# Two encoder layers on one core: the ends and heads of three stages run in two halves of the tokens

## The chip, the cores and the metric

The kernel runs on one core of a Trainium2 chip. The metric is the device time of one execution in microseconds. Engines are called as in the profile: PE is TensorE (PEld its weight loads), DVE VectorE, ACT ScalarE, POOL GpSimd, SP SyncE.

## The reference

Two layers of a streaming encoder for 512 prompt tokens and 32 sample tokens, width 1024, all in float32. The two groups have their own conditioning vector and share the weights.

```python
for i in range(2):
    sh1, sc1, gt1, sh2, sc2, gt2 = adaln(c, w_ada[i], b_ada[i])
    h = modulate(rms_norm(x, norm_mix[i]), sh1, sc1)        # x/rms * gain * (1 + sc) + sh
    mix = gla_mixer(h) if i == 0 else diff_attention(h)     # w_in, mixer, w_out
    x = x + gt1 * mix
    h = modulate(rms_norm(x, norm_ffn[i]), sh2, sc2)
    up = h @ w_in                                           # 1024 -> 5632, causal conv of width 3
    u, gate = split(conv(up))
    x = x + gt2 * ((silu(gate) * u) @ w_out)                # 2816 -> 1024
```

rms_norm needs the sum of squares over the 1024 features of a token; a token's norm depends on no other token. Between two sub-layers the whole x has to be summed before the first matmul of the next sub-layer. There are four such norms; the first stands at the start of the kernel, and the other three are called stage 1 (after the GLA output projection gout, before the up projection of layer 0), stage 2 (after layer 0's down projection, before the attention's projections dk and dq) and stage 3 (after the attention's output projection doutB, before layer 1's up projection).

## The kernel before, in words

Activations lie transposed: features on the 128 partitions, T = 544 tokens (512 prompt, 32 sample) in the free dimension, 8 tiles of 128 features (KT = 8, index k or m). xT is the residual stream, h_hi and h_lo the modulated norm, split in a high and a low part. A product of float32 values is made of three matmuls on such parts, w_hi h_hi, w_hi h_lo and w_lo h_hi (function three, lines 537 to 539).

Weights are streamed in blocks of 256 output features (list BL). SP loads block n into w_raw[n % 3] once block n-3 is used up; ACT copies it into w_hi[n % 2] (split, line 991) once block n-2 is used up, and DVE makes w_lo[n % 3] (low, line 1402). A block is four units: two output tiles t, each in two halves of 272 tokens. The first half holds prompt tokens only, the second 240 of them and the 32 sample tokens. A unit is one PSUM bank: 24 matmuls (8 k times 3), 12 for the last down part (0, 3, b) of layer 0 (4 k), 6 for a unit of doutB, which has 8 tiles in two halves, 16 units. UNITS is the order in which PE runs them, place_units gives each a bank, and bank_free lets PE wait until the unit that last had the bank is evacuated (U_PREV, U_EVAC). For gout, down and dout the evacuation is DVE's stream_unit (line 1516), which adds gate times product to xT: one operation for a first half, two for a second, because prompt and sample have different gates. For up it is ACT's copies (lines 1242 to 1249), one unit after the other, followed by the bias pass (1251), DVE's convolution (1724, 1725), ACT's silu, DVE's product and so on, tile after tile, in one program order on each engine.

At a stage, before the change: ACT squares the eight tiles of xT (square, line 1004), each after both halves of the tile are evacuated; POOL adds them up in acc (sum_tiles, line 466); PE sums acc and the last square over the partitions with a matrix of ones (column_sums, line 634, in banks 4 and 5); ACT makes the root (Ln and Exp, lines 1018 and 1019). Then, for each k, DVE makes sq = xT * gain * root (scaled, line 1459), ACT h_hi (modulated, line 1032) and DVE h_lo (modulated_lo, line 1466), two operations each: 512 prompt and 32 sample columns. Tile k+1 is scaled before h_lo of tile k. PE runs identity matmuls meanwhile (keep_warm, line 639: 8 before the sums, 20 behind them), and then the first block of the next sub-layer k-major over all its four units (first_block), so that it can begin with tile 0. Both w_hi buffers and the order of splits matter here: norm() makes w_lo of the second next block before the tiles.

In stage 2 the attention's constants (lambda) are made behind the norm on DVE and ACT, and only then ACT evacuates dk's units (lines 1063, 1064). head_sums sums squares over each head on PE into bank 7, for head_norms on ACT.

## Time and profile before

| | us |
|---|---|
| median of 3 runs | 1448.27 |
| lowest, highest | 1446.2, 1449.78 |
| the profiled execution | 1450.13 |
| its span | 1448.3 |

| engine | busy us | share of the span |
|---|---|---|
| PE | 1419.4 | 98% |
| PEld | 1334.9 | 92% |
| DVE | 939.3 | 65% |
| ACT | 644.1 | 44% |
| POOL | 88.3 | 6% |

PE's busy time counts every matmul, the identity matmuls of keep_warm too, and a matmul's duration overlaps its neighbours': 272 columns are shown at about 0.29 us, while such matmuls start 0.13 us apart. The column PEclk of the timelines by stretch is the clock that PE was granted, as a share of 2.4 GHz; 0.50 is 1.2 GHz. A row of a timeline gives the start, the duration, what it is and how many were merged; the bracket at its end is the engine's idle time ahead of it and what ended that. The DMA queues moved 174 MB.

### The profile page before, as it was taken

The page shows a single profiled execution, that of the slowest core. Times are in us where ns is not written, and L with a number is a line of the kernel's source. Part 1 is how long each engine was busy: PE and PEld are TensorE (multiplying, and loading weights), DVE is VectorE, ACT ScalarE, POOL GpSimd, SP SyncE. Part 2 cuts the span into 40 slices and gives each one's busy share as a digit, 9 for nine tenths or more (in the row PEclk, how much of TensorE's full clock was granted, in tenths as well). Part 3 has the DMA queues.
Part 4 walks back from the last instruction along what each step waited for, and adds up shares of the span by engine and source line. Part 5 has one row for each costly group of instructions (what it writes and reads, how often), then busy time and mean ns, then how long its engine had stood idle before and what let it go on. Part 6 is the DMA issues. An engine that isn't in the chain of part 4 may idle for free.

```text
span 1448.3 us, 26742 instructions
## 1 busy us (share of the span) xinstructions
PE 1419.4 (98%) x11192; PEld 1334.9 (92%) x11192; DVE 939.3 (65%) x1511; ACT 644.1 (44%) x1408; POOL 88.3 (6%) x141
## 2 busy tenths in 40 slices
PE   8999999999999999999999999999999999999999
PEld 6888877999999999999988787879899999999999
DVE  4576676567787887978655555465777755455454
ACT  4543343346555254242354555553465552552421
POOL 0000000120000100100300000000200000000000
PEclk9999999999999999999999999999999999999999
DMA  9434334133443643635422122212324313213212
GB/s 382 152 117 142 128 121 134 67 117 107 141 147 111 222 149 110 235 122 166 142 106 89 69 79 81 78 59 77 122 90 144 117 66 108 86 69 105 78 62 106
DMA packets 36388, 174.00 MB, mean 120 GB/s; under 512 B 4107, under 2 KB 6283, under 8 KB 25900
## 3 DMA queue, kind: packets, MB, share of 16 engines
q1 hardware_dynamic: 21356, 118.52, 23.3%
q0 software_dynamic: 14912, 53.78, 10.7%
q8 instruction: 88, 1.44, 0.4%
q14 instruction: 32, 0.26, 0.1%
HBM read 164.37 MB, written 7.91 MB: 119 GB/s over the span
## 4 chain that ended last, share of the span: by engine, by line
PE 65%; DVE 6%; ACT 2%; DMA 2%; issue 2%; POOL 1%; DVEq 0%; POOLq 0%; ACTq 0%
PE ps L537 20%; PE ps L539 19%; PE ps L538 19%; DMA a_raw<-in_ada_r 2%; DVE a_prod L1434 2%; PE ps L890 1%; PE ps L932 1%; DVE w_lo L1402 1%; POOL acc L466 1%; PE ps L844 1%; PE ps L910 1%; ACT w_hi L991 1%; PE ps L575 1%; DVE sq L1459 1%; DVE h_lo L1466 0%
## 5 line engine op out<-in xcount | busy, mean ns | idle before, releaser
L537 PE MATMUL ps<-h_hi,w_hi 128*128 128x272 f32 x2080 | 610.2, 293 | 5.6 <-DVE S_out L1622 2.5
L539 PE MATMUL ps<-h_hi,w_lo 128*128 128x272 f32 x2080 | 604.1, 290 | 0.0
L538 PE MATMUL ps<-h_lo,w_hi 128*128 128x272 f32 x2080 | 600.6, 289 | 0.0
L537 PEld LDWEIGHTS ps<-h_hi,w_hi 128*128 128x128 f32 x2080 | 393.8, 189 | 19.5 <-issue 8.7
L538 PEld LDWEIGHTS ps<-h_lo,w_hi 128*128 128x128 f32 x2080 | 394.3, 190 | 1.2 <-issue 1.2
L539 PEld LDWEIGHTS ps<-h_hi,w_lo 128*128 128x128 f32 x2080 | 393.2, 189 | 0.0
L1402 DVE TENSOR_TENSOR w_lo<-w_raw,w_hi 128x2048 fp32r<-128x2048 f32 (+2 forms) x109 | 226.8, 2081 | 91.5 <-ACT w_hi L991 83.4
L991 ACT CAST w_hi<-w_raw 128x2048 fp32r<-128x2048 f32 (+2 forms) x109 | 188.2, 1727 | 216.5 <-PE ps L539 184.8
L537 PE MATMUL ps<-act_hi,w_hi 128*128 128x272 f32 (+1 forms) x704 | 203.7, 289 | 2.0 <-DVE xT L1516 2.0
L538 PE MATMUL ps<-act_lo,w_hi 128*128 128x272 f32 (+1 forms) x704 | 204.0, 290 | 0.0
L539 PE MATMUL ps<-act_hi,w_lo 128*128 128x272 f32 (+1 forms) x704 | 203.4, 289 | 0.0
L1516 DVE SCALAR_TENSOR_TENSOR xT<-ps,ada,xT 128x272 f32<-128x272 f32 (+2 forms) x264 | 97.0, 402 | 93.3 <-PE ps L539 92.5
L1434 DVE SCALAR_TENSOR_TENSOR a_prod<-a_raw,c_row 128x1025 f32<-128x1025 f32 x112 | 137.0, 1223 | 10.4 <-DMA a_raw<-in_ada_r 9.5
L1724 DVE SCALAR_TENSOR_TENSOR cv<-up,vec,cv 128x546 f32<-128x546 f32 x88 | 69.3, 787 | 102.7 <-ACT cv L1251 102.6
L537 PEld LDWEIGHTS ps<-act_hi,w_hi 128*128 128x128 f32 x704 | 133.0, 189 | 2.6 <-DVE w_lo L1402 1.8
L539 PEld LDWEIGHTS ps<-act_hi,w_lo 128*128 128x128 f32 x704 | 133.3, 189 | 0.0
L538 PEld LDWEIGHTS ps<-act_lo,w_hi 128*128 128x128 f32 x704 | 133.0, 189 | 0.0
L1245 ACT COPY up<-ps 128x240 f32<-128x240 f32 x88 | 31.9, 362 | 114.0 <-PE ps L539 113.1
L1251 ACT ACTIVATE cv<-up,vec 128x546 f32<-128x546 f32 x88 | 74.6, 848 | 2.9
L537 PE MATMUL ps<-w_hi,h_hi 128*128 128x256 f32 x256 | 74.4, 291 | 1.1 <-ACT qk L1049 1.1
L538 PE MATMUL ps<-w_lo,h_hi 128*128 128x256 f32 x256 | 72.4, 283 | 0.0
L539 PE MATMUL ps<-w_hi,h_lo 128*128 128x256 f32 x256 | 71.9, 281 | 0.0
(260 smaller groups left out, 1672.2 us busy)
## 6 DMA issues: line engine op xcount, KB each, us to landing
w_raw<-in_wst SPq DMA_DIRECT2D x73, 1024.0 KB, 4.8
a_raw<-in_ada_r POOLq DMA_DIRECT2D x56, 512.5 KB, 4.4
w_raw<-in_wst SPq DMA_DIRECT2D x28, 768.0 KB, 4.2
a_raw<-in_ada_g POOLq DMA_DIRECT2D x24, 512.0 KB, 3.5
a_pro<-in_ada_w SPq DMA_DIRECT2D x8, 1024.0 KB, 18.1
w_raw<-in_wst SPq DMA_DIRECT2D x8, 512.0 KB, 3.4
xT<-in_xT SPq DMA_DIRECT2D x4, 544.0 KB, 6.6
out<-kT POOLq DMA_DIRECT2D x4, 544.0 KB, 3.0
```

Source lines behind the costliest of these rows:

```text
L466: pool.tensor_tensor(acc[:, :], first, sq[:, m % 2, :], ALU.add).then_inc(acc_ok, 1)
L537: mm(out, lhs_hi, rhs_hi, start=first, stop=False)
L538: mm(out, lhs_hi, rhs_lo, start=False, stop=False)
L539: return mm(out, lhs_lo, rhs_hi, start=False, stop=last)
L575: ins = mm(ps[TS * j:TS * (j + 1), U_BANK[u], 0:BC], x[:, k, :], f32(w[:, k, :]), start=(term == 0 and k < 4), stop=(term == 1 and k >= 4) ...
L991: act.copy(w_hi[:, n % 2, 0:m], w_raw[:, n % 3, 0:m]).then_inc(w_hi_ok, 1)
L1245: act.copy(x[:, 2 + HALF:2 + TP], b1[:, 0:PB])
L1251: A_(cv1[:, t, :], x[:, 0:W], ACT.Identity, scale=conv_c[:, 6 * l, ft:ft + 1], bias=conv_c[:, 6 * l + 3, ft:ft + 1]).then_inc(up_ok, 1)
L1402: TT(w_lo[:, n % 3, 0:m], w_raw[:, n % 3, 0:m], f32(w_hi[:, n % 2, 0:m]), ALU.subtract).then_inc(w_lo_ok, 1)
L1434: STT(out=prod_gla if gla else a_prod[:, :], in0=x, scalar=1.0, in1=c, op0=ALU.mult, op1=ALU.mult, accum_out=ada[:, l, 2 * b + t, grp:grp ...
L1516: ins = STT(out=xT[:, m, c0:c1], in0=src[:, at:at + c1 - c0], scalar=ada[:, l, (gate_row % 6) * KT + m, grp:grp + 1], in1=xT[:, m, c0:c1], ...
L1724: step.then(STT(out=cv1[:, t, :], in0=x[:, 1:W + 1], scalar=w(1), in1=cv1[:, t, :], op0=ALU.mult, op1=ALU.add))
```

## The change

The last two blocks ahead of a norm and the first two behind it become pairs (PAIRS): gout 2 and 3, down (0, 3, 2) and (0, 3, 3), dk 0 and dq 0, up 0 and up 1 of both layers. A pair's eight units run the first halves of all four output tiles, then the second halves. doutB runs its eight first halves and then its eight second halves. The pairs dk/dq and up/up take banks 0, 1, 2, 3, 7, 6, 0, 1 in this order, since 4 and 5 hold the column sums. Each half has its own squares (tiles 4 to 7 in stages 1 and 2, all in stage 3), POOL sums, column sums (stats), root and modulated tiles. Half 0's column sums stand after the pair's fifth unit (after the eleventh of doutB), half 1's inside the next pair after k = 1. The keep_warm matmuls of the three stages are gone. On ACT and DVE the tiles of half 0 stand between the last evacuations, squares and splits, in an order written out by hand that differs by stage. A pair behind a norm (first_pair) runs its first two units of each half k-major, the others unit by unit. In ffn, ACT copies the first halves of both tiles of up 0 at once (head_in), and the split and w_lo of up 2 stand behind the first tile instead of the second. In stage 2 head_sums moves between the last two dq units, and two of its sums use bank 6.

```diff
-KMAJOR = [("qk", 0), ("gout", 0), ("up", 0, 0, 0), ("dk", 0), ("up", 1, 0, 0)]
+KMAJOR = [("qk", 0), ("gout", 0)]
+PAIRS = [(("gout", 2), ("gout", 3)), (("down", 0, 3, 2), ("down", 0, 3, 3)), (("dk", 0), ("dq", 0))]
+PAIRS += [(("up", l, 0, 0), ("up", l, 0, 1)) for l in range(DEPTH)]
+PAIR_OF = {a: b for a, b in PAIRS}
+PAIRED = [x for pair in PAIRS for x in pair]
+PAIR_BANKS = [0, 1, 2, 3, 7, 6, 0, 1]
...
+        UNITS += [(_b, m, half) for half in range(2) for m in range(KT)]
+    elif _name in PAIR_OF:
+        UNITS += [(n, t, half) for half in range(2) for n in (_b, _b + 1) for t in range(2)]
...
+        if BL[n] in PAIRED:
+            at = u - FIRST_U[BN[next(a for a, z in PAIRS if BL[n] in (a, z))]]
+            b = at % 4 if kind in ("gout", "down") else PAIR_BANKS[at]
...
+H_BASE = (0, KT, 2 * KT, 4 * KT, 6 * KT)
+NORM_H = (0, 2 * KT, 4 * KT, 6 * KT)
+XS_BASE = (0, KT, 3 * KT, 5 * KT)
+NORM_PIECES = {w: [(m, None) for m in range(4)] + [(m, half) for half in range(2) for m in range(4, KT)] for w in (1, 2)}
+NORM_PIECES[3] = [(m, half) for half in range(2) for m in range(KT)]
...
+                for m, half in ACC_PIECES[which]:
+                    c = PIECE_COLS[half]
+                    pool.wait_ge(sq_ok, sq_at(which, m, half))
+                    if m == 1 and half != 1:
+                        pool.wait_ge(xs_ok, XS_BASE[which])
                     else:
-                        pool.wait_ge(xs_ok, KT * which)
-                    first = sq[:, 0, :] if m == 1 else acc[:, :]
-                    pool.tensor_tensor(acc[:, :], first, sq[:, m % 2, :], ALU.add).then_inc(acc_ok, 1)
+                        pool.wait_ge(acc_ok, acc_at(which, m, half) - 1)
+                    first = sq[:, 0, c] if m == 1 else acc[:, c]
+                    pool.tensor_tensor(acc[:, c], first, sq[:, m % 2, c], ALU.add).then_inc(acc_ok, 1)
...
-            def stats(which):
-                keep_warm(WARM_SUMS, 7)
-                pe.wait_ge(acc_ok, 6 * which + 7)
-                column_sums(acc, True, False)
-                pe.wait_ge(sq_ok, KT * which + KT)
-                column_sums(sq[:, (KT - 1) % 2, :], False, True).then_inc(sums_ok, 1)
-                keep_warm(WARM_ROOT, 7)
+            def stats(which, half):
+                c = PIECE_COLS[half]
+                pe.wait_ge(acc_ok, acc_at(which, KT - 2, half))
+                mm(ps[:, 4 + half, 0:HALF], ones[:, :], acc[:, c], start=True, stop=False)
+                pe.wait_ge(sq_ok, sq_at(which, KT - 1, half))
+                mm(ps[:, 4 + half, 0:HALF], ones[:, :], sq[:, (KT - 1) % 2, c], start=False, stop=True).then_inc(sums_ok, 1)
+
+            def first_pair(which, name):
+                us = pair_units(name)
+                stage = (0, 2, 3, 4)[which]
+                for half in range(2):
+                    if half == 0:
+                        pe.wait_ge(w_lo_ok, BN[name] + 1)
+                    for u in us[4 * half:4 * half + 2]:
+                        bank_free(u)
+                    for k in range(KT):
+                        pe.wait_ge(h_ok, H_BASE[stage] + KT * half + k + 1)
+                        for u in us[4 * half:4 * half + 2]:
+                            ins = three(*unit_terms(u, k), k == 0, k == KT - 1)
+                            if k == KT - 1:
+                                ins.then_inc(unit_done, 1)
+                        if half == 0 and k == 1:
+                            stats(which, 1)
+                    if half == 0:
+                        units(us[2:4])
+                    elif which == 2:
+                        unit(us[6])
+                        head_sums(0, 0)
+                        unit(us[7])
+                    else:
+                        units(us[6:8])
...
-            for b in range(1, 4):
-                units(block_units(("gout", b)))
-            stats(1)
+            units(block_units(("gout", 1)))
+            us = pair_units(("gout", 2))
+            units(us[0:5])
+            stats(1, 0)
+            units(us[5:8])
...
-            units(block_units(("doutB", 0)))
-            stats(3)
+            units(DOUT_B[0:KT + 3])
+            stats(3, 0)
+            units(DOUT_B[KT + 3:])
...
+            def half_root(which, half):
+                act.wait_ge(sums_ok, sums_at(which, half))
+                c = PIECE_COLS[half]
+                step.then(A_(acc[:, c], ps[:, 4 + half, 0:HALF], ACT.Ln, bias=eps[:, :], scale=1.0 / D))
+                A_(acc[:, c], acc[:, c], ACT.Exp, scale=-0.5).then_inc(rstd_ok, 1)
+
+            def half_modulated(which, half, ks):
+                l, sub = which // 2, which % 2
+                for k in ks:
+                    act.wait_ge(xs_ok, XS_BASE[which] + KT * half + k + 1)
+                    for grp, c in ((0, slice(0, HALF)),) if half == 0 else ((0, slice(HALF, TP)), (1, slice(TP, T))):
+                        ins = A_(h_hi[:, k, c], sq[:, k % 2, c], ACT.Identity, bias=ada[:, l, 3 * sub * KT + k, grp:grp + 1])
+                    ins.then_inc(h_hi_ok, 1)
...
+                n = BN[name + (0,)]
+                square(which, 0)
+                square(which, 1)
+                split(n + 2)
+                ready_root()
+                square(which, 2)
+                square(which, 3)
+                split(n + 3)
+                for m in range(4, KT):
+                    square(which, m, 0)
+                square(which, 4, 1)
+                half_root(which, 0)
+                if which == 1:
+                    half_modulated(which, 0, (0, 1))
+                    square(which, 5, 1)
+                    split(n + 4)
+                    half_modulated(which, 0, (2, 3))
+                    square(which, 6, 1)
+                    half_modulated(which, 0, (4, 5))
+                    square(which, 7, 1)
+                    split(n + 5)
+                    half_modulated(which, 0, (6, 7))
+                else:
+                    half_modulated(which, 0, (0,))
+                    split(n + 4)
+                    square(which, 5, 1)
+                    square(which, 6, 1)
+                    half_modulated(which, 0, (1,))
+                    square(which, 7, 1)
+                    half_modulated(which, 0, (2, 3))
+                    split(n + 5)
+                    half_modulated(which, 0, range(4, KT))
+                half_root(which, 1)
+                half_modulated(which, 1, range(KT))
...
+                            if BL[n] not in PAIR_OF:
+                                head_in(u0, t, l, tile)
+                            elif t == 0:
+                                head_in(u0, 0, l, tile)
+                                head_in(BU[n][2], 1, l, tile)
...
-                            if t == 1:
+                            if t == (0 if BL[n] in PAIR_OF else 1):
...
-            evacuate_all(dq0[0:2])
+            us, dv0 = pair_units(("dk", 0)), block_units(("dv", 0))
+            evacuate_all(us[0:7])
             head_norms(0, 0)
-            evacuate(dq0[2])
+            evacuate(us[7])
...
+                square(3, m, 0)
+            for m in range(4):
+                square(3, m, 1)
+            half_root(3, 0)
+            half_modulated(3, 0, (0,))
+            square(3, 4, 1)
+            square(3, 5, 1)
+            half_modulated(3, 0, (1,))
+            square(3, 6, 1)
+            square(3, 7, 1)
+            half_modulated(3, 0, (2, 3))
             split(BN[("up", 1, 0, 1)])
-            modulate_all(3)
+            half_modulated(3, 0, range(4, KT))
+            half_root(3, 1)
+            half_modulated(3, 1, range(KT))
...
+            def half_tiles(which, half, ks):
+                l, sub = which // 2, which % 2
+                for k in ks:
+                    if k == 0:
+                        dve.wait_ge(rstd_ok, sums_at(which, half))
+                        half_scaled(which, half, 0)
+                    if k + 1 < KT:
+                        half_scaled(which, half, k + 1)
+                    dve.wait_ge(h_hi_ok, NORM_H[which] + KT * half + k + 1)
+                    for grp, c in ((0, slice(0, HALF)),) if half == 0 else ((0, slice(HALF, TP)), (1, slice(TP, T))):
+                        ins = STT(out=h_lo[:, k, c], in0=sq[:, k % 2, c], scalar=ada[:, l, 3 * sub * KT + k, grp:grp + 1], in1=f32(h_hi[:, k, c]),
+                                  op0=ALU.add, op1=ALU.subtract)
+                    ins.then_inc(h_ok, 1)
+
+            def stage_end(which, name, gate_row, junk_cols, before, n_ada):
+                def out(u):
+                    n, t, half = UNITS[u]
+                    b = BL[n][-1]
+                    stream_unit(u, 2 * b + t, half, gate_row, junk_cols, None if before is None else unit_at(before + (b,), t, half))
+
+                n = BN[name + (2,)]
+                us = pair_units(name + (2,))
+                for u in us[0:4]:
+                    out(u)
                 make_gain(which, (0, KT), n_ada)
-                low(BN[{1: ("up", 0, 0, 1), 2: ("dq", 0), 3: ("up", 1, 0, 1)}[which]])
-                dve.wait_ge(rstd_ok, which + 1)
-                rms = (acc[:, 0:TP], acc[:, TP:T])
-                scaled(which, 0, rms)
-                for k in range(KT):
-                    if k + 1 < KT:
-                        scaled(which, k + 1, rms)
-                    modulated_lo(which, k)
+                out(us[4])
+                if which == 1:
+                    half_tiles(which, 0, (0, 1))
+                    out(us[5])
+                    low(n + 2)
+                    half_tiles(which, 0, (2, 3))
+                    out(us[6])
+                    half_tiles(which, 0, (4, 5))
+                    out(us[7])
+                    half_tiles(which, 0, (6, 7))
+                    low(n + 3)
+                else:
+                    out(us[5])
+                    half_tiles(which, 0, (0,))
+                    out(us[6])
+                    low(n + 2)
+                    out(us[7])
+                    half_tiles(which, 0, range(1, KT))
+                    low(n + 3)
+                half_tiles(which, 1, range(KT))
...
+            last_out(DOUT_B[0:KT])
+            make_gain(3, (0, KT), 44)
+            last_out(DOUT_B[KT:KT + 4])
+            half_tiles(3, 0, (0,))
+            last_out(DOUT_B[KT + 4:KT + 6])
+            half_tiles(3, 0, (1,))
+            last_out(DOUT_B[KT + 6:])
+            half_tiles(3, 0, range(2, KT))
+            low(BN[("up", 1, 0, 1)])
+            half_tiles(3, 1, range(KT))
```

## Rows read from the trace of the kernel before

**Rows 1.** The page, part 1: busy us, share, instructions.

```profile
PE 1419.4 (98%) x11192; PEld 1334.9 (92%) x11192; DVE 939.3 (65%) x1511; ACT 644.1 (44%) x1408; POOL 88.3 (6%) x141
```

**Rows 2.** Timeline of PE, stage 1: start, duration, instruction, count, idle before.

```profile
305.28 1.95 PE L639 MATMUL ps<-cst 128*128 128x128 f32 x16
307.07 1.08 PE L634 MATMUL ps<-acc,ones 128*128 128x272 f32 x4
307.99 1.08 PE L634 MATMUL ps<-sq,ones 128*128 128x272 f32 x4
...
313.86 0.37 PE L537 MATMUL ps<-h_hi,w_hi 128*128 128x272 f32 x1 [0.33 <-DVE h_lo L1466]
314.06 0.29 PE L538 MATMUL ps<-h_lo,w_hi 128*128 128x272 f32 x1
314.19 0.28 PE L539 MATMUL ps<-h_hi,w_lo 128*128 128x272 f32 x1
```

**Rows 3.** Timeline of PE, stage 2.

```profile
717.66 1.95 PE L639 MATMUL ps<-cst 128*128 128x128 f32 x16
...
726.78 0.36 PE L537 MATMUL ps<-h_hi,w_hi 128*128 128x272 f32 x1
...
741.28 0.36 PE L537 MATMUL ps<-h_hi,w_hi 128*128 128x272 f32 x1 [0.66 <-ACT kT L1064]
```

**Rows 4.** Timeline of PE, stage 3.

```profile
1034.60 1.95 PE L639 MATMUL ps<-cst 128*128 128x128 f32 x16
...
1043.93 0.36 PE L537 MATMUL ps<-h_hi,w_hi 128*128 128x272 f32 x1
```

**Rows 5.** Timeline of DVE in stage 1's norm, then line 1459 (ns min/median/max).

```profile
313.75 0.92 DVE L1459 SCALAR_TENSOR_TENSOR sq<-xT,gain,acc 128x512 f32<-128x512 f32 x2
314.58 0.91 DVE L1466 SCALAR_TENSOR_TENSOR h_lo<-sq,ada,h_hi 128x512 fp32r<-128x512 f32 x2
315.52 0.91 DVE L1459 SCALAR_TENSOR_TENSOR sq<-xT,gain,acc 128x512 f32<-128x512 f32 x2
...
L1459 DVE SCALAR_TENSOR_TENSOR sq<-xT,gain,acc x64: 244/496/752, 21.3 to 1053.4; 128x512 f32<-128x512 f32 x32, 128x32 f32<-128x32 f32 x32
```

**Rows 6.** Timelines of ACT (root) and DVE (w_lo), stage 1.

```profile
309.10 0.71 ACT L1018 ACTIVATE acc<-ps,eps 128x544 f32<-128x544 f32 x1 [0.52 <-PE ps L634]
...
308.68 2.29 DVE L1402 TENSOR_TENSOR w_lo<-w_raw,w_hi 128x2048 fp32r<-128x2048 f32 x1 [2.48 <-issue]
```

**Rows 7.** Timelines of ACT and DVE, the split of down (0, 3, 3).

```profile
706.91 1.04 ACT L991 CAST w_hi<-w_raw 128x1024 fp32r<-128x1024 f32 x1
...
707.98 1.55 DVE L1402 TENSOR_TENSOR w_lo<-w_raw,w_hi 128x1024 fp32r<-128x1024 f32 x1 [1.67 <-ACT w_hi L991]
```

**Rows 8.** Timeline of ACT behind stage 1: up 0's and up 1's tiles.

```profile
326.60 0.39 ACT L1242 COPY up<-ps 128x272 f32<-128x272 f32 x1 [2.09 <-PE ps L539]
...
330.01 1.90 ACT L991 CAST w_hi<-w_raw 128x2048 fp32r<-128x2048 f32 x1
...
334.40 0.85 ACT L1251 ACTIVATE cv<-up,vec 128x546 f32<-128x546 f32 x1
...
340.53 0.18 ACT L1249 COPY new_conv<-ps 128x4 f32<-128x4 f32 x1
```

**Rows 9.** Timeline of PE after an idle time, then stretches with granted clock.

```profile
253.70 0.60 PE L537 MATMUL ps<-h_hi,w_hi 128*128 128x272 f32 x1 [2.53 <-DVE S_out L1622]
254.09 0.43 PE L538 MATMUL ps<-h_lo,w_hi 128*128 128x272 f32 x1
254.32 0.43 PE L539 MATMUL ps<-h_hi,w_lo 128*128 128x272 f32 x1
...
254.00:256.00 2.00, 2.00 (x10) 0.50 0.00 0
256.00:257.00 1.00, 1.00 (x8) 0.68 0.00 0
```

**Rows 10.** Line 466, POOL's adds (ns min/median/max).

```profile
L466 POOL TENSOR_TENSOR acc<-acc,sq x15: 1334/1359/2918, 277.6 to 1036.0; 128x544 f32<-128x544 f32 x15
```

More of the change, by code:

```diff
@@ L127, in place_units, with piece_count @@
         last[b] = u
-        on_act = kind in ACT_KINDS
-        counts[on_act] += 1
-        evac_no.append(counts[on_act])
+    evac_no = [0] * len(UNITS)
+    for n, name in enumerate(BL):
+        if name[0] == "up" and name in PAIRED:
+            us = BU[n] if name not in PAIR_OF else [BU[n][i] for i in (0, 2, 1, 3)]
+        elif name in PAIR_OF:
+            us = range(FIRST_U[n], FIRST_U[n] + 8)
+        elif name in PAIRED:
+            us = []
+        else:
+            us = range(FIRST_U[n], LAST_U[n] + 1)
+        for u in us:
+            on_act = BL[UNITS[u][0]][0] in ACT_KINDS
+            counts[on_act] += 1
+            evac_no[u] = counts[on_act]
     return bank, prev, evac_no
 U_BANK, U_PREV, U_EVAC = place_units()
+head_bank = lambda p, idx: 6 if p == 0 and idx in (1, 3) else 7
+H_BASE = (0, KT, 2 * KT, 4 * KT, 6 * KT)
[3 more added lines that the diff above has]
+NORM_PIECES[3] = [(m, half) for half in range(2) for m in range(KT)]
+ACC_PIECES = {w: [p for p in NORM_PIECES[w] if 1 <= p[0] < KT - 1] for w in NORM_PIECES}
+PIECE_COLS = {None: slice(0, T), 0: slice(0, HALF), 1: slice(HALF, T)}
+def piece_count(first, pieces, which, m, half):
+    n = first + sum(len(pieces[w]) for w in pieces if w < which)
+    return n + 1 + next(i for i, p in enumerate(pieces[which]) if p in ((m, half), (m, None)))
+sq_at = lambda which, m, half: piece_count(KT, NORM_PIECES, which, m, half)
+acc_at = lambda which, m, half: piece_count(KT - 1, ACC_PIECES, which, m, half)
+sums_at = lambda which, half: 2 * which + half
 on_act = lambda u: BL[UNITS[u][0]][0] in ACT_KINDS
-block_units = lambda name: list(range(FIRST_U[BN[name]], LAST_U[BN[name]] + 1))
+block_units = lambda name: BU[BN[name]]
+pair_units = lambda name: list(range(FIRST_U[BN[name]], FIRST_U[BN[name]] + 8))
 WARM_COLS = (512, 272, 512, 272, 512, 256)
@@ L166 @@
 DOUT_A = [u for b in range(4) for u in block_units(("doutA", b))]
-DOUT_B = block_units(("doutB", 0))
+DOUT_B = list(range(FIRST_U[BN[("doutB", 0)]], LAST_U[BN[("doutB", 0)]] + 1))
 TAIL_A = 4
@@ L1003, in square, with square_unit @@
                         act.wait_ge(acc_ok, max(1, m - 2))
-                A_(sq[:, m % 2, :], xT[:, m, :], ACT.Square).then_inc(sq_ok, 1)
-            def square_unit(which, m):
+                A_(sq[:, m % 2, c], xT[:, m, c], ACT.Square).then_inc(sq_ok, 1)
+            def square_unit(which, m, half):
                 if which == 3:
-                    return FIRST_U[BN[("doutB", 0)]] + 2 * m + 1
-                name = {1: ("gout", m // 2), 2: ("down", 0, 3, m // 2)}[which]
-                return FIRST_U[BN[name]] + 2 * (m % 2) + 1
+                    return DOUT_B[KT * half + m]
+                return unit_at({1: ("gout", m // 2), 2: ("down", 0, 3, m // 2)}[which], m % 2, half)
             def ready_root():
@@ L1489, in evacuate @@
                     b = BL[n][1]
[L1490 removed]
+                    stream_unit(u, 2 * b + t, half, 6 + 2, 0, unit_at(("down", 0, 3, b), t, half))
                 if kind in ("v", "dv"):
@@ L1695, in _ @@
             output_lo(oT, 1, 7)
-            for b in range(4):
+            for b in range(2):
                 stream_out(("gout", b), 2, 0, None)
-            norm(1, 20)
+            stage_end(1, ("gout",), 2, 0, None, 20)
             def ffn(l):
@@ L1711, in ffn @@
                             dve.wait_ge(arow_ok, FIRST_GATES_DONE if l == 0 else ROWS_DONE)
-                        for b in range(D // BC):
+                        for b in range(2 if (l, c) == (0, 3) else D // BC):
                             stream_out(("down", l, c, b), 6 * l + 5, 2, before, l == 0 and c < 3)
+                        if (l, c) == (0, 3):
+                            stage_end(2, ("down", 0, 3), 5, 2, before, 32)
                         before = ("down", l, c)
@@ L1884, in _, with last_out @@
             evacuate_all(DOUT_A[-TAIL_A + 2:])
-            for u in block_units(("doutB", 0)):
-                n, m, half = UNITS[u]
-                stream_unit(u, m, half, 6 + 2, 0, DOUT_A[2 * m + half])
-            norm(3, 44)
+            def last_out(us):
+                for u in us:
+                    n, m, half = UNITS[u]
+                    stream_unit(u, m, half, 6 + 2, 0, DOUT_A[2 * m + half])
+            last_out(DOUT_B[0:KT])
[8 more added lines that the diff above has]
+            half_tiles(3, 1, range(KT))
             ffn(1)
```

130 lines of the change are left out of this document (58 added, 72 removed).

## The prediction

> **What bounds the kernel now.** The page comes first: TensorE (PE) is busy over nearly the whole span [rows 1]. That can't be taken as useful work, so the next view is PE's timeline at the three norms inside the kernel (stages 1, 2, 3 below: after gout, after the last down of layer 0, after doutB). In stage 1 the last real matmul starts before 305.28, then come warm-up matmuls on the identity, the column sums (two sets, each 0.92 from 307.07 to 307.99), more warm-up, and the first real matmul at 313.86 [rows 2]: 8.6 us without real work. Real 272-column matmuls then start every 0.126 us (314.06 to 314.19 is the pitch, rounded), so 24 of them, one unit of a full block, take 3.03 us, a unit of the last down 1.53 and one of doutB 0.76. The following block goes tile by tile: 12 matmuls are 1.51 us, but VectorE (DVE) makes one tile of the norm per 1.77 us (313.75 to 315.52) [rows 5], so seven more waits of 0.26, 1.8 in all. Stage 1 spends 10.4 us beyond its real matmuls. Stage 2: 717.66 to 726.78 is 9.1, the same 1.8, and 0.8 before bank 0 is free at 741.28: 11.7 [rows 3]. Stage 3: 1034.60 to 1043.93 is 9.3, plus 1.8: 11.1 [rows 4]. Together 33 us, of which 5.5 are sums that stay: 27.7 us is the ceiling of the change.
>
> **The prices.** A DVE operation of the norm takes 0.75 us on 512 columns and 0.24 on 32 [rows 5]; on the line between them 272 columns take 0.50. A tile was four such operations in 1.77. Taking off 0.42 for each pair that becomes one 272-column operation, the first half costs 0.94 per tile; taking off 0.29 for each 512 that becomes 240, the second half costs 1.20. Both halves: 17.1 us of DVE instead of 14.2, because fixed costs and the sample columns' operations don't shrink. Bounds: 0.80 and 1.0 per tile if only the streaming counted, 1.2 and 1.4 if a 272-column operation cost nearly what 512 does; I take the line. The half root is 0.9 (0.71 for one of its two full steps [rows 6]), a half square 0.40, as a 272-column copy [rows 8]. Splitting a weight block is 1.90 on ScalarE (ACT) and then 2.29 on DVE [rows 6, 8], for the small down blocks 1.04 and 1.55 [rows 7].
>
> **Stage 1, worked forward.** The pair gout 2, 3 takes 24.2 us from 281.1, with the first-half sums (0.92) after its fifth unit, so PE ends it at 306.2. The first-half sums don't wait: the fourth unit ends at 293.2, and its evacuation, square and sum are over before 296.2. The root is there at 298.4; DVE makes tiles 0 and 1, evacuates a unit (301.4), waits for ACT's split (303.8), makes w_lo of up 0 (306.1, just in time), tiles 2 to 5 with a unit between (310.7), the last unit (311.3). Behind that unit's evacuation ACT squares tile 7 (311.8) and only then splits up 1 (313.6). PE, having begun the k-major pair at 306.2, stops after k=1 at 307.7 for the second-half sums, whose last square ends at 311.8: 3.6 us lost. Tiles 6, 7 end at 314.9, w_lo of up 1 at 317.2; PE gets there at 316.9. Then 6.05 for up 1's first half and 6.05 for up 0's second: 329.3. DVE's second-half tiles end at 327.5, so they don't bind. The pair of up blocks ends at 335.4; before it ended at 313.86 + 12.4 + 1.5 + 12.1 = 339.9. That is 4.5 us early, but the next wait takes it: up 2's second unit goes into bank 1, which held the very last unit of the pair. Its evacuation is the fourth tile of ACT's chain. From that chain before, the bias pass of the third tile at 334.40 to the last copy at 340.53 is 6.3 to its end [rows 8]. In the new order the chain starts at 329.0 with the first block's second half; copies, bias pass, split 1.9, DVE's convolutions with a 2.2 us w_lo between them put that third tile's silu at 337.9 and the fourth evacuation at 341.8. PE wants bank 1 at 338.4 and waits 3.5; before it started that unit at 342.9. Kept of stage 1: 1.0 us.
>
> **Stage 2.** Two new waits come first. down 3's w_lo is needed after two units instead of four (708.5), and is ready at 709.5, as now (707.98 + 1.55) [rows 7]: 1.1 us lost. dk's split has to wait for the sixth unit (716.7) and stands behind a tile of the norm: ACT ends it at 720.3, DVE at 722.6, while PE is done with down and sums at 719.8: 2.9 lost. The first-half tiles then run at DVE's 0.94 against PE's 0.76, with dq's split in the middle of them (+1.1), to 730.2; w_lo of dq at 732.5, PE idle from 731.2. Then 12.1 us to 744.6, a wait for ACT to empty bank 0, which it does only after the lambda steps (745.4, the 0.8 of rows 3 again). Before, two units after 741.28 was 747.3. Kept: 1.9 us.
>
> **Stage 3.** doutB's first-half sums are wanted after 11 units, at 1030.7. POOL's six half adds follow each other at 0.86 (1.36 for a full one [rows 10], halved, with the hand-over) and end at 1031.5: 0.8 lost. DVE then carries ten evacuations and tile 0 and 1; the last square, behind unit 16's evacuation and ACT's other squares, is at 1040.2, so the second-half sums end at 1041.3 instead of 1038.7. Tiles end at 1046.1, w_lo of up 1 at 1048.4 (PE 1.2 idle), 12.1 to 1060.5, and the same chain as in stage 1 frees bank 1 at 1073.1. Before, PE began that unit at 1043.93 + 26.0 + 3.0 = 1073.0. Kept: -0.1.
>
> Sum of the order alone: 2.8 us faster.
>
> **What the idle time costs.** The warm-up matmuls are gone, and PE now stands still for 2.9 to 3.6 us where it never did. In this trace an idle time of 2.53 us ahead of 253.70 left the granted clock at 0.50, the 1.2 GHz level, until within the stretch 256 to 257; matmuls started every 0.23 us instead of 0.126 [rows 9]. Some 13 of them lose 0.1 each: 1.3 us a fall. In stage 1's sums wait the fall delays k=2 to 7, which has only 0.3 us of slack: 1.2. In stages 1 and 3 the wait for bank 1 has nothing behind it: 1.3 each. The falls inside stages 2 and 3 are covered by the later waits for w_lo (1.2 us each). Bounds: none of them falls, 0; all fall uncovered (seven places), 9. I take 3.8.
> **POOL beside DVE.** Before, no POOL sum ran beside a norm tile; now nine half adds do. The rows have one add at 2.92 us against a median of 1.36 [rows 10], so something holds an add up, and the reverse may hold for DVE's tiles: from 0 to 9 x 0.7 = 6 us. Most of the adds fall where DVE waits for ACT anyway; I take 0.5.
> The Trainium skill (SBUF — State Buffer, SBUF: two separate sides) says that GpSimd and a VectorE operation with two SBUF inputs take one port pair for a whole instruction, and the loser blocks. It speaks against this change: by it every colliding add would delay a tile by up to its whole length, the 6 us above; the long add agrees, and no row here shows DVE as the loser.
>
> Sum: -2.8 + 3.8 + 0.5 = +1.5 us on the profiled execution's 1450.13 (span 1448.3 and 1.8 around it), 1451.6. That execution is 1.9 above the median of the runs, 1448.27; so 1449.8 in terms of the median.
>
> **Rivals.**
> *No measurable change* (forecast, 0.45): 1449.8, own range 1444 to 1452.6. About 0.3%, 4.3 us, is what a measurement can tell here.
> *The early ends are kept* (0.27): ACT's chain or the bank doesn't bind (for: only 13 us of one chain at two places; against: bank 1 really is the last written and first reused). Then stage 1 keeps 4.5, stage 2 1.9, stage 3 about 3.3 (1069.95 against 1066.6), 9.7 in all: 1438.5. The full hiding of 27.7 (1420.6) is in this case, at 0.03; the order of splits behind evacuations speaks against it.
> *Slower through the clock* (0.28): every stop of PE (sums, w_lo, bank 1, seven in all) ends at the low level, and slow matmuls push the next split and evacuation later, so nothing is covered: -2.8 + 9 + 0.5 = +6.7, 1455. For: there's now nothing to fill the stops, and a 2.53 us idle was enough. Against: several stops are broken by the sums' matmuls. It decides from the fifth uncovered fall.
> *The halves don't overlap at all* (within the first case): if w_lo came after the tiles everywhere, DVE's 2.9 extra per stage would replace the removed gap, and the time again stays near the old.
>
> **Chances.** Faster by over 0.3%: 0.27 of the second case and 0.02 of the first. Slower: 0.22 of the third and 0.02 of the first. Within: the rest, 0.47. The likeliest is 1449.8. For 8 in 10 the range goes down to the second rival's 9.7 us without the full hiding, 1439, and up to the third's 1455.
>
> **What would show it.** After gout, up 0's first matmul at about 306, a gap after k=1 ended by ACT's square; a wait of about 3.5 us ahead of up 2's second unit, on the ACT copy of line 1249's kind; the granted clock below 1 right behind it. In stage 2, waits on w_lo ahead of down 3, dk and dq, and dv 0 starting 2 us earlier. If up 2's second unit doesn't wait, stages 1 and 3 are wrong and the kernel is faster; if the clock stays at 1.00 everywhere, 3.8 us of the sum are wrong.

## The result: 0.5% slower, and the profile after

| | before | after |
|---|---|---|
| median of 8 runs | 1449.44 | 1455.51 |
| lowest, highest | 1446.2, 1451.05 | 1451.93, 1461.91 |
| profiled execution | 1450.13 | 1451.93 |
| granted clock of the profiled execution | 0.994 | 0.989 |

The ratio is 1.0048, with an interval of 1.0026 to 1.0071: 7.0 us slower (the two medians are 6.1 apart). The forecast was 1449.8, no measurable change, with a range up to 1455. A stop, below, is an idle time of PE, and a fall is a drop of the granted clock to 0.50, the 1.2 GHz level. The first lines of the page of after, against [rows 1]:

```profile
span 1449.8 us, 26539 instructions
PE 1403.0 (97%) x11024; PEld 1319.4 (91%) x11024; DVE 946.6 (65%) x1559; ACT 653.0 (45%) x1454; POOL 89.8 (6%) x153
```

PE has 168 matmuls fewer, the identity ones, and is busy 16 us less, yet the span is longer. A lower busy time is here no gain: what was filler is now idle. PE's timeline of after shows where (start, duration, what, and in the bracket the idle time ahead and what ended it; a choice of the rows with a bracket, each of them the first matmul behind its stop):

```profile
306.33 0.73 PE L689 MATMUL ps<-acc,ones 128*128 128x272 f32 x2 [1.85 <-POOL acc L511]
308.58 1.28 PE L691 MATMUL ps<-sq,ones 128*128 128x272 f32 x2 [1.52 <-ACT sq L1080]
339.42 0.59 PE L582 MATMUL ps<-h_hi,w_hi 128*128 128x272 f32 x1 [3.16 <-ACT new_conv L1363]
500.22 0.36 PE L582 MATMUL ps<-h_hi,w_hi 128*128 128x272 f32 x1 [1.76 <-DVE xT L1682]
710.28 0.40 PE L582 MATMUL ps<-act_hi,w_hi 128*128 128x272 f32 x1 [0.96 <-DVE w_lo L1526]
723.44 0.39 PE L582 MATMUL ps<-h_hi,w_hi 128*128 128x272 f32 x1 [2.84 <-DVE w_lo L1526]
1031.61 0.73 PE L689 MATMUL ps<-acc,ones 128*128 128x272 f32 x2 [1.37 <-POOL acc L511]
1038.55 0.57 PE L582 MATMUL ps<-h_hi,w_hi 128*128 128x272 f32 x1 [1.99 <-DVE xT L1682]
1049.64 0.39 PE L582 MATMUL ps<-h_hi,w_hi 128*128 128x272 f32 x1 [1.10 <-DVE w_lo L1526]
1074.14 0.39 PE L582 MATMUL ps<-h_hi,w_hi 128*128 128x272 f32 x1 [3.16 <-ACT new_conv L1363]
```

The gaps of [rows 2 to 4], 8.6 to 9.3 us, are gone: up 0 begins 25.08 us after gout 2, as worked out. In their place are shorter stops. The longest, 3.16 us, is ahead of the second unit of up 2, which waits for ACT to empty bank 1, once in each layer. In the windows around the first (stretch, busy time, clock, DMA share, GB/s):

```profile
338.00:340.00 2.00, 0.58 (x2) 0.69 0.00 0
340.00:345.00 5.00, 5.00 (x24) 0.50 0.02 3
345.00:347.00 2.00, 2.00 (x15) 0.85 0.00 0
```

Behind it PE is at the 1.2 GHz level for all of 340 to 345; 24 matmuls take 5.60 us instead of 3.0, and the next 24 take 3.30.

Starts of the same real matmul in each trace cut the time in stretches whose lengths can be compared. The last column is the run e2 below, whose clock has no fall from gout 2 on. The stretches begin at: gout 2; up 3 of layer 0; the last down's third block, (down, 0, 3, 2); dv 0; doutB; up 3 of layer 1.

| stretch | before | after | difference | forecast | e2 |
|---|---|---|---|---|---|
| start to gout 2 (same code) | 281.12 | 277.65 | -3.47 | 0 | 281.46 |
| stage 1, to up 3 | 70.57 | 73.68 | +3.11 | -1.0, clock +2.5 | 69.93 |
| layer 0's ffn | 353.73 | 354.78 | +1.05 | 0 | 353.28 |
| stage 2, to dv 0 | 49.85 | 48.60 | -1.25 | -1.9 | 48.62 |
| attention, to doutB | 265.27 | 265.07 | -0.20 | 0 | 265.12 |
| stage 3, to up 3 | 61.24 | 63.50 | +2.26 | +0.1, clock +1.3 | 63.49 |

From gout 2 on after is 5.0 us longer, and the forecast said 1.5 (with POOL's 0.5). That the profiled execution came out at 1451.93 beside a forecast of 1451.6 is luck of the first row: in thirteen executions of kernels with the same code up to there, gout 2 starts between 277.26 and 282.06. Of the 3.47, 2.6 are two falls that before has there and after has not. One is that of [rows 9]; after idled 2.68 us ahead of the same matmul and kept its clock, and the stretch from there to gout 2 is 26.12 instead of 27.42:

```profile
251.53 0.39 PE L582 MATMUL ps<-h_hi,w_hi 128*128 128x272 f32 x1 [2.68 <-DVE S_out L1787]
251.00:256.00 5.00, 4.47 (x35) 1.00 0.01 5
```

### The profile page after: what moved, and what is told of

Read it like the earlier page. It is cut to its first block, busy times and chain, and to the rows that moved or that the text cites. A ratio compares the mean times of both kernels' runs of the same rounds, so it can differ in the third digit from the quotient of the medians.

```text
span 1449.8 us, 26539 instructions
## 1 busy us (share of the span) xinstructions
PE 1403.0 (97%) x11024; PEld 1319.4 (91%) x11024; DVE 946.6 (65%) x1559; ACT 653.0 (45%) x1454; POOL 89.8 (6%) x153
## 4 chain that ended last, share of the span: by engine, by line
PE 84%; DVE 7%; ACT 4%; issue 3%; DMA 2%; POOL 0%; DVEq 0%; SPq 0%; POOLq 0%; ACTq 0%
PE ps L582 25%; PE ps L584 24%; PE ps L583 24%; DVE w_lo L1526 2%; ACT w_hi L1066 2%; PE ps L968 1%; PE ps L1010 1%; PE ps L620 1%; DMA a_raw<-in_ada_r 1%; PE ps L922 1%; DVE xT L1682 1%; DVE sq L1598 1%; PE ps L988 1%; DVE h_lo L1611 1%; DVE a_prod L1558 1%
```

## The experiments

Theory A: the loss is the wait for bank 1 and what the clock does behind it. Rivals: the stops inside the heads, POOL's adds, or a gain given back in layer 0's ffn. The ratios are to before, run beside each kernel. The first four ran together, on one chip.

**e1, other banks.** Up 2's units go to banks that were emptied longer ago.

```diff
             b = u - FIRST_U[n]
+        elif kind == "up" and BL[n][2:] == (0, 2):
+            b = (7, 6, 2, 3)[u - FIRST_U[n]]
```

> The changed kernel with one edit: the third up block of each layer (up 2) takes banks 7, 6, 2, 3 instead of 0, 1, 2, 3, so its second unit no longer goes into the bank that the pair's last unit left. Theory A (the wait for bank 1 holds the stage ends back, and the clock falls behind it): both idle times of 3.16 us and the 2.9 us of slow matmuls behind the first go, 7 to 10 us off the changed kernel, some 1447 us. Rival B (ACT's and DVE's chain sets the pace anyway): the next bank or weight block takes over the wait within the same two blocks, under 2 us off, 1454 us.

Measured: 1446.71, 0.9988 (0.9977 to 0.9999), 8.7 us off the changed kernel by the ratios. Both waits of 3.16 are gone from the timeline, and stage 3's stretch is 60.05, 1.2 less than before's. One bank choice turns the change from 0.5% slower to not slower. The profiled execution is the slowest of the eleven, 1452.91: it has a fall in stage 1's head and one in layer 0's ffn, behind a wait of 3.00 us for DVE at 502.36. The Trainium skill (Perfetto Trace Analysis, Matmuls under Optimizing Tensor Performance) says that independent groups of matmuls should rotate through different PSUM banks, so that one's evacuation overlaps the next one's matmuls; the two kernels rotate in different orders, and this pair of runs agrees where the bank had been emptied in time, with 6.3 us of waits gone.

**e2, fills at every stop.** Identity matmuls (keep_warm) ahead of the stops in the heads, and 13 between up 2's first and second unit.

```diff
+                        elif kind == "up" and (c, b) == (0, 2):
+                            us = block_units(name)
+                            unit(us[0])
+                            keep_warm(13, 5)
+                            units(us[1:])
```

> The changed kernel with identity matmuls, about as many as each stop of PE is long, ahead of every stop: 8 and 6 around the second-half sums of stage 1, 12 ahead of dk and 3 ahead of its second tile, 5 ahead of stage 3's first-half sums, 8 ahead of up 0 of layer 1, 4 ahead of its up 1, and 13 ahead of up 2's second unit in both layers. Theory A (the loss is the low clock behind the stops): the order of waits stays as it is, the granted clock stays at 1.00 from the first norm on, 5 to 7 us off, 1449 us or the time of before, and the spread of the runs falls to that of before. Rival B (the loss is the order itself: new waits and DVE's extra operations): within 2 us of the changed kernel.

Measured: 1450.24, 1.0012 (1.0003 to 1.0021), clock 0.994. So some 5.2 us of the 7.0 are the clock's and 1.7 the order's; after's own ratio is known to about 3 us, e2's to 1.3.

**e3, later second-half sums**: after k=5 of the pair instead of k=1.

> The changed kernel with the second half's column sums behind k = 5 of the first pair instead of behind k = 1, at all three stages. If the stop of 3.4 us in stage 1 costs by itself it costs nothing in the order, because the weights of up 1 are late anyway (w_lo at the same place): the order theory says 0 us. The clock theory says that tiles 2 to 5 fill the stop, the fall there goes, and 1 to 3 us come off. Against both: if the later sums delay the second half's root, the second-half tiles start later and up 2 too, 1 to 2 us slower.

Measured: 1454.13, 1.0039 (1.0027 to 1.0052), within the interval of after. Stage 1's stretch to up 2 shrinks by 0.23 only (30.13 against 30.36), and the fall behind bank 1 stays: the place of the sums isn't the cause. The stop was moved and not removed, since PE now waits 1.81 us for a tile at 312.69, with a fall behind it.

**e4, before without its identity matmuls.**

> The kernel before without the identity matmuls at its three norms (8 and 20 each), nothing else. PE then idles some 6 us at a norm. Clock theory: the granted clock falls at all three, and the first tiles of the block behind the norm, 12 matmuls in 2.7 us at 1.2 GHz against DVE's 1.77 us a tile, run late: 1.5 to 3 us a stage, 5 to 9 us slower than before. Rival: if the low level hardly matters beside DVE's pace, under 2 us slower.

Measured: 1453.62, 1.0035 (1.0022 to 1.0049), clock 0.984. Its first real matmuls behind the three roots:

```profile
314.65 0.56 PE L537 MATMUL ps<-h_hi,w_hi 128*128 128x272 f32 x1 [5.82 <-DVE h_lo L1464]
731.67 0.56 PE L537 MATMUL ps<-h_hi,w_hi 128*128 128x272 f32 x1 [4.45 <-DVE h_lo L1464]
1050.18 0.56 PE L537 MATMUL ps<-h_hi,w_hi 128*128 128x272 f32 x1 [4.45 <-DVE h_lo L1464]
```

They last 0.56 where 0.39 is usual behind a stop: they start at the low level. Stage 1 gets little longer for it (up 0 to up 2 in 26.21 against 25.75), stage 2 0.87, stage 3 more (doutB to layer 1's up 0 in 24.79 against 23.39). Together that is 2.7 us; 2.8 more in this execution came in layer 0's ffn, behind a fall at 503. By the medians the fillers were worth 5 us to before.

**e6, only up 2's wait is filled.** The keep_warm(13, 5) of e2 alone.

> After's code with 13 identity matmuls between the first and the second unit of the third up block, so that TensorE is busy while it waits for bank 1 (both layers); the other stops are left bare. It separates the fall behind that wait from the falls at the stops inside the heads. Theory A (that wait's fall is the large one): the wait of 3.2 stays, the units behind it take 3.0 to 3.1 instead of up to 5.6, and the time comes down from after's 1.0048 by 2.6 to 5 us, to 1.001 to 1.003. Rival (the falls inside the heads make the difference): 1.004 or more of before, and the clock stays at 0.989 or less.

Measured: 1451.61, 1.0016 (1.0007 to 1.0025). The rows around the wait, with the fill in it:

```profile
339.84 3.06 PE L684 MATMUL ps<-cst 128*128 128x128 f32 x26
343.16 0.40 PE L582 MATMUL ps<-h_hi,w_hi 128*128 128x272 f32 x1 [0.26 <-ACT new_conv L1368]
343.40 0.29 PE L583 MATMUL ps<-h_lo,w_hi 128*128 128x272 f32 x1
343.52 0.28 PE L584 MATMUL ps<-h_hi,w_lo 128*128 128x272 f32 x1
343.64 0.29 PE L582 MATMUL ps<-h_hi,w_hi 128*128 128x272 f32 x1
```

The unit still starts 6.33 us after its predecessor, but its matmuls are 0.12 us apart at once. From 1.0048 to 1.0016 is 4.6 us by the ratios (2.7 by the medians), most of what e2 won with all its fills: the larger part of the clock's cost sits behind the two bank waits. By the same reckoning the stops inside the heads account for 0.6. That is less sure: in e6's profiled execution stage 1's head alone, up 0 to up 2, takes 31.73 against 29.38 in e2, with a fall behind its two bare stops.

**e5, banks and fills** (of e2 those in the heads).

> After's code with both cures at once: the third up block's units on banks 7, 6, 2, 3, and identity matmuls where TensorE still stops (second-half sums of stage 1, before w_lo of up 1, dk and dq, first-half sums of stage 3). Theory A (the two costs are separate: the wait on bank 1, and the clock at the other stops): the bank alone gave 0.9988 of before with its clock at 0.988 in the profiled run; the fills alone gained 5.3 us, of which the two bank waits' falls, about 2.6 each, are already gone with the bank. So 1 to 3 us more than the bank alone: 0.997 of before, about 1444 to 1445, clock 0.993 or more. Rival (the falls at the short stops cost nothing, since the stop behind them takes it up): the same as the bank alone, 0.9988, with the scatter from run to run unchanged.

Measured: 1443.58, 0.9976 (0.9964 to 0.9988), 4.6 us faster than before by the medians and 3.5 by the ratio. It differs from e1 by the fills in the heads alone, and they bring 1.7 us by the ratios, 2.8 by the distances from before's medians; the intervals overlap. So the stops inside the heads cost between 0.6 and 2.8 us, and the runs don't tell it closer.

**e7, POOL's half adds on 16 columns.** The sums of the squares leave out the other columns of each half.

```diff
+                    if half is not None:
+                        c = slice(c.start, c.start + 16)
+                        first = sq[:, 0, c] if m == 1 else acc[:, c]
```

> After's code with GpSimd's adds on a half cut to 16 of their columns (the sums of squares of the halves are thus left out but for these). Theory A (stage 3's 2 us over the forecast come from GpSimd's adds: they end late, 1.37 at the first-half sums, and run beside DVE's tiles, whose 272-column operations then take 0.7 to 1.0 instead of 0.5): the waits at the first-half sums (1.85 in stage 1, 1.37 in stage 3) go, the h_lo tiles take 0.5, the wait for w_lo of dk and up 1 shrinks by 0.5 to 1, and the stretch from doutB to up 3 of layer 1 is 1.5 to 2 us shorter than after's 63.50. Rival (DVE's own queue is late: its evacuation of doutB's unit in bank 0 and the splits behind ACT): only the sums' waits go and the next wait grows by the same, the stretch stays within 0.5 of 63.50. Total under A 2 to 4 us below after (1.002 to 1.003 of before), under the rival 1.004 to 1.005.

Measured: 1453.34, 1.0040 (1.0027 to 1.0054). doutB to layer 1's up pair takes 17.09 instead of 18.77: 1.7 us. The stretch to up 3 is 63.35 all the same, since in this execution a fall came behind the wait for bank 1 (4.64 for the unit against 3.10), and the ratio lies where the rival had put it. POOL in stage 3, first of after, then of this run:

```profile
1027.13 4.42 POOL L511 TENSOR_TENSOR acc<-acc,sq 128x272 f32<-128x272 f32 x5 [0.60 <-ACT sq L1080]
1033.25 0.77 POOL L511 TENSOR_TENSOR acc<-acc,sq 128x272 f32<-128x272 f32 x1 [0.60 <-ACT sq L1080]
1040.78 1.02 POOL L511 TENSOR_TENSOR acc<-acc,sq 128x272 f32<-128x272 f32 x1 [0.45 <-ACT sq L1080]
```

```profile
1034.21 0.22 POOL L514 TENSOR_TENSOR acc<-acc,sq 128x16 f32<-128x16 f32 x1 [0.60 <-ACT sq L1083]
1041.76 0.48 POOL L514 TENSOR_TENSOR acc<-acc,sq 128x16 f32<-128x16 f32 x1 [1.64 <-ACT sq L1083]
```

In after an add comes every 0.91 in the chain ahead of the first-half sums; a single one takes 0.77, and 1.02 at 1040.78, beside DVE's tiles. In this run a single one is 0.22, and 0.48 at the same place. DVE's timeline there has 0.50 for every 272-column operation of the norm in both runs, so in stage 3 POOL yields, not DVE. The expected 1.5 to 2 us came, but through the late chain; the part of theory A about slower tiles fell for stage 3. In stages 1 and 2 of after one tile each did suffer, and POOL more; DVE's two rows, then POOL's two adds, of which the first, 2.54 of the 3.48, ran beside a w_lo of 2.29, and last that add in e7:

```profile
305.89 0.69 DVE L1611 SCALAR_TENSOR_TENSOR h_lo<-sq,ada,h_hi 128x272 fp32r<-128x272 f32 x1 [0.50 <-ACT h_hi L1107]
724.25 1.00 DVE L1611 SCALAR_TENSOR_TENSOR h_lo<-sq,ada,h_hi 128x272 fp32r<-128x272 f32 x1
721.47 3.48 POOL L511 TENSOR_TENSOR acc<-acc,sq 128x272 f32<-128x272 f32 x2 [4.28 <-ACT sq L1080]
724.59 2.00 POOL L514 TENSOR_TENSOR acc<-acc,sq 128x16 f32<-128x16 f32 x1 [4.83 <-ACT sq L1083]
```

On 16 columns, 0.22 us of work, the add still lasts 2.00, so it lost 1.78; the full one, 0.77 by itself, lost 1.77. What an add loses is set by the w_lo beside it and not by its own size. DVE's two slow tiles take 0.50 again in e7.

**e10, one ScalarE operation moved.** The silu of c_row stood in the chain that frees bank 1, in both kernels. ACT's timeline of after ahead of 339.42, which answers to [rows 8]:

```profile
335.58 0.66 ACT L1372 ACTIVATE cv<-cv 128x546 f32<-128x546 f32 x1 [1.07 <-DVE cv L1892]
336.15 1.90 ACT L1375 ACTIVATE c_row<-c_row 128x2048 f32<-128x2048 f32 x1
337.95 0.63 ACT L1378 CAST act_hi<-cv 128x546 fp32r<-128x546 f32 x1
339.18 0.18 ACT L1363 COPY new_conv<-ps 128x4 f32<-128x4 f32 x1
```

```diff
-                                if tile == 2 * FT * l + 3:
+                                if tile == 2 * FT * l + 4:
```

> After's code with one ScalarE operation moved: the silu of c_row (1.90 us), which stands between the third tile's silu and the fourth evacuation of the chain that frees bank 1, goes behind the fourth tile's silu, in both layers. Theory A (the chain's length in ScalarE's program order sets the wait ahead of up 2's second unit): the wait of 3.16 becomes 1.2 to 1.4 in both layers, 3.8 us less, and after so short a wait the clock stays at 1.00, which returns up to the 4.6 us that the filled wait showed: 0.999 to 1.002 of before. Rival (the same time is lost a tile later, since ScalarE does the pass anyway and the products for act_hi wait): the waits shrink but the stretches up to up 3 keep 6.3 us for the second unit and its follower together; 1.003 or more.

Measured: 1451.85, 1.0027 (1.0015 to 1.0039). The rows of this run, ACT's and then PE's two waits:

```profile
340.15 0.65 ACT L1378 CAST act_hi<-cv 128x546 fp32r<-128x546 f32 x1 [0.79 <-DVE cv L1901]
341.40 0.18 ACT L1363 COPY new_conv<-ps 128x4 f32<-128x4 f32 x1
```

```profile
341.63 0.42 PE L582 MATMUL ps<-h_hi,w_hi 128*128 128x272 f32 x1 [2.26 <-ACT new_conv L1363]
1076.13 0.39 PE L582 MATMUL ps<-h_hi,w_hi 128*128 128x272 f32 x1 [2.26 <-ACT new_conv L1363]
```

The wait is 0.9 shorter, not 1.9: the pass had covered a hand-over, silu to DVE's product to ACT's act_hi, that now shows as 0.79 of idle. So ACT's chain is what holds bank 1, and the expectation for the wait missed by leaving this out. The time lies between the two theories' figures.

**e8 and e9, is the gain given back in layer 0's ffn?** Both leave out all but 64 columns of the rows' transfers, e8 in the code of before, e9 in that of e5.

> The code of before with the transfers of the rows that VectorE turns into layer 0's gates and scales (a_raw, 512.5 KB each) cut to their first 64 columns, all but the first; the gates and scales of the later stages are thus computed from the wrong data, the operations of every engine stay. It is the base for the run behind it. Theory A (layer 0's ffn is held by these transfers: VectorE stands 9.5 us for a_raw in it, and TensorE then 1.6 at 490.01 for an evacuation queued behind): VectorE's waits for a_raw vanish, TensorE's wait at 490 too, and the stretch from up 3 to down 3 falls from 353.73 by 1 to 2 us; the kernel 0.9985 to 1.0 of before. Rival (it is not these transfers): the stretch stays at 353.7 and the ratio at 1.000.

> The halves with both cures (banks 7, 6, 2, 3 and identity matmuls at the stops) and with the same cut of the rows' transfers as in the run ahead of it. It tells whether what the halves win in stage 1 (4.0 us by up 3 of layer 0) is given back in layer 0's ffn, where the stretch from up 3 to down 3 was 355.31 against 353.73. Theory A (the transfers of the rows come at their own pace and take back what comes early): the stretch is the same in this run as in the one before it, and the distance between the two kernels is larger than the 3.5 us measured with full transfers, by 1 to 2 us: about 5 to 5.5 us, 0.996 against 0.999 to 1.0. Rival (the longer stretch was chance of one execution): the distance stays at 3.5 us.

Measured: 1447.53, 0.9996 (0.9987 to 1.0005), and 1444.47, 0.9970 (0.9959 to 0.9981). Their distance is 3.1 us by the medians and 3.8 by the ratios; with full transfers it was 4.6 by the medians and 3.5 by the ratios. It doesn't clearly grow, so theory A is not supported. The ffn's stretch fell in both profiled executions, 353.73 to 352.06 and 355.31 to 352.86, and PE's wait at 490.01 from 1.59 to 0.83; it was expected to vanish. That the transfers hold the stretch by some 2 us in either kernel fits these pairs but isn't shown: the other executions differ by more in this stretch, and e8's ratio has 1 in its interval.

**e11, banks, fills and c_row moved.**

> The halves with other banks and filled stops, and c_row's silu moved as in the run ahead of it. Theory A (with banks 7, 6, 2, 3 the chain no longer holds TensorE, so its length costs nothing): the same as the banks with fills, 0.9976 of before, within 0.1%. Rival (ScalarE's lateness at the head still costs something in the waits of 0.4 to 0.5 for up's evacuation behind it, at 371 us): 0.5 to 1 us less, 0.997.

Measured: 1442.76, 0.9960 (0.9947 to 0.9974): the fastest of all, 6.2 us under the median of before beside it and lower than either theory had it. Against e5 the intervals overlap, and whether c_row's place adds to it stays open; its profile has no wait for up's evacuation any more, where e5's had two of 0.4, but one of 1.0 for w_lo instead. The two bank waits as PE's waits view gives them (in total, times, longest), for after and for e10; e1's, e5's and e11's have no such line:

```profile
PE ps L582 <- ACT new_conv L1363: 6.3, 2, 3.2
```

```profile
PE ps L582 <- ACT new_conv L1363: 4.5, 2, 2.3
```

## Why the prediction was wrong, step by step

**Right.** Stage 1's end and beginning: the pair in 25.1 us, measured 25.08. The two waits at the second-half sums, 3.6 together, measured 1.85 and 1.52. The wait for bank 1: its cause (last written, first reused), its releaser, and its size, 3.5 forecast, 3.16 and 3.16 measured. The waits for w_lo in stage 2: 1.1 and 2.9 forecast, 0.96 and 2.84 measured. Stage 2 kept 1.25 of the 1.9. That the early ends are mostly eaten was right too: without falls the order keeps 0.64 in stage 1. So was the account of the falls inside the heads. In stage 1 the fall at the sums cost 1.0 where 1.2 was taken (up 0 to up 2 in 30.36, 29.38 in e2). Those in stages 2 and 3 were covered by later waits: stage 2 takes 48.60 with its fall and 48.62 without, doutB to layer 1's up 2 takes 48.03 either way, and the wait for dq's w_lo, worked out at 1.3 and there in e2, is gone in after:

```profile
732.50 0.39 PE L582 MATMUL ps<-h_hi,w_hi 128*128 128x272 f32 x1 [1.12 <-DVE w_lo L1538]
```

**The two terms of the sum that failed.** The order was taken at -2.8, with 0.5 for POOL -2.3; by e2 it is +1.7. The clock was taken at +3.8; by e2 and the result it is +5.2. The first misses by 4.0, the second by 1.4. By the stretches, where e2's order comes to -0.2, 2.15 of its miss are stage 3's. Before's median moved as well, from 1448.27 of three runs to 1449.44 of eight.

**Failed: the size of a fall.** The step "some 13 of them lose 0.1 each: 1.3 us a fall" took one fall behind a 2.53 us idle [rows 9] as the price. For that fall it holds: the same stretch without it is 1.3 shorter. Behind waits for bank 1 of 3.15 to 3.16 us, the unit that takes 3.0 took 5.60 and 3.10 in after, 4.64 and 4.40 in e3, 5.60 and 4.64 in e7: from nothing to 2.6 us. By the ratios the two waits cost 4.6 (after to e6), where 2.6 had been taken; the other stops 0.6 (e6 to e2) to 1.7 (e1 to e5), where 1.2 had been taken. The sum of 3.8 should have been 5.2, and the highest price stood where nothing lay behind.

**Failed: stage 3's first-half sums and what follows.** "0.8 lost" was 1.37, ahead of 1031.61, and then the pair's k=0 waited 1.99 for DVE's evacuation of doutB's unit in bank 0, which the working didn't name. All later steps came 2 us later than worked out, and in e2, without a fall, the stretch was 2.25 over before's, against +0.1. e7 gives 1.7 of it to the length of POOL's adds, although the wait of 1.99 stays in it. The 0.5 for POOL beside DVE was the wrong mechanism at the right engine: two DVE tiles lost 0.2 and 0.5, and the cost was POOL's own lateness. One add took 2.54 us beside a w_lo of 2.29, against 0.77 alone. The rule that the prediction cited from the Trainium skill (SBUF — State Buffer, SBUF: two separate sides), one port pair locked for a whole instruction, agrees with these rows in kind, above all with the add on 16 columns that lasted 2.00, with POOL as the loser most of the time; the 6 us that it would make of nine adds did not come.

**Failed: from the profiled execution to the median.** I took off 1.9 because before's was that far above its median. But after's eight runs lie from 1451.93 to 1461.91, the profiled one is the lowest, and the clock goes with them, 0.989 to 0.990 in the four fastest and 0.982 to 0.986 in the four slowest. A fall that comes in one execution and not in the next moves the time, and the median isn't the profile less a constant. Before's eight runs span 5 us and after's ten. Which stops widen them isn't shown: e5's and e6's runs, where the bank waits are gone or filled, span five, but so do e7's four, and e1's, with the bank waits gone, span nine.

**The rivals.** "Slower through the clock" named the sign and, at 1455, the time. Its account was other than what happened: it wanted seven uncovered falls on an order that wins 2.8; found were two in after's profiled execution, 1.0 in stage 1's head and 2.8 behind the first wait for bank 1, on an order that loses 1.7 by the medians. By the stretches of e2's profiled execution the order is level, -0.2. Of the 1.9 between these figures 1.3 come from the executions taken: before's profiled one lies 1.6 above the median of the runs beside e2, e2's own 0.3 above its median. The rest stays open. "The early ends are kept" failed at bank 1 as argued, and e1 shows what it was worth.

**Not foreseen**: layer 0's ffn, +1.05, where DVE's rows wait for their transfers. Over the thirteen profiled executions this stretch lies between 352.06 and 358.98, and e1, e10 and e4, the three longest, have a fall behind a wait for DVE's evacuation at about 502. What of it is chance in single executions was not settled.

## What to carry to other kernels

When work is reordered in halves, look at which PSUM bank the next block takes: the bank emptied last must be reused last, or the early end only waits there. Fillers taken away belong in the sum twice, as time and as clock, and a stop with nothing behind it is the one to fill or to remove. Compare stretches between the same instructions of two traces before the totals: here 3.5 us of luck ahead of the change, most of it two falls that didn't come, hid a miss of 3.5 us behind it.

## What the runs showed of the hardware

An idle of the same 3.16 us cost 2.6 us in one layer and 0.1 in the other of the same execution. Between 340 and 345 the clock of after was 0.50, right behind 1074.14 it was 1.00:

```profile
1074.00:1076.00 2.00, 1.86 (x15) 1.00 0.00 0
1076.00:1080.00 4.00, 4.00 (x34) 1.00 0.00 0
```

Shorter idles had a fall behind them elsewhere: 1.85 and 1.52 us close together (308 to 310: 0.51), 2.84 and then 0.85 (726 to 730: 0.50). Ahead of one and the same matmul an idle of 2.53 us had a fall behind it in before, and 2.68 us had none in after. So a stop's length alone doesn't tell whether the level falls. Filled with identity matmuls, the same wait cost 0.1 us behind it in either layer of e2 and e6 (3.11 and 3.11; 3.11 and 3.12, against 3.01).

```profile
308.00:310.00 2.00, 1.42 (x4) 0.51 0.02 4
726.00:730.00 4.00, 4.00 (x15) 0.50 0.70 222
```

A POOL add on 16 columns, 0.22 us by itself, and one on 272, 0.77 by itself, took 2.00 and 2.54 us beside the same DVE operation of 2.29 us: each lost 1.8.
